# The first two conditioning sections of a decoder layer on TensorE instead of VectorE

### What does this kernel compute?

```python
cond = jax.nn.silu(c)                                    # (1, 1024)
mod = cond @ w_ada[i] + b_ada[i]                         # (1, 6 * 1024): 24 MB of weights for one row
sh1, sc1, g1, sh2, sc2, g2 = jnp.split(mod, 6, axis=-1)
h = modulate(x, norm_mix[i], sh1, sc1)                   # rms_norm(x) * gain * (1 + sc1) + sh1
y = dilated_mixture_attention(h, attn_w_in[j], attn_w_out[j])
x = x + g1[:, None, :] * y
h = modulate(x, norm_ffn[i], sh2, sc2)
x = x + g2[:, None, :] * conv_ffn(h, ffn_w_up[i], ffn_conv_w[i], ffn_conv_b[i], ffn_w_down[i])
return rms_norm(x, norm_final)
```

### What does the change do?

For sections 0 and 1 the eight elements of silu(c) become the stationary operand, one column at a time, and the strips move: 32 products with one row of output each, 512 columns wide. The two strips of a tile go to rows 0 and 64 of a bank, and the halves of a section to two banks. VectorE copies row 0, ScalarE row 64 into `acc`, which is cleared at the start; `sum_ada` and what follows are as before. VectorE, not GpSimd, scales `hT`. The other four sections stay on VectorE.

```diff
+FIRST = 2
+LAST_ADA = ("ada", FIRST - 1, KT // 2 - 1)
...
+        ada_bank = (banks[2:4], banks[6:8])
...
+            if kind == "ada" and name[1] < FIRST:
+                if name[2] == KT // 2 - 1:
+                    return [(ada_full, 2 * (name[1] + 1))]
+                return [(ada_used, (KT // 2 - 1) * name[1] + name[2] + 1)]
...
         def _(pool):
+            nc.gpsimd.memset(acc[:], 0.0).then_inc(zeroed, 1)
             nc.gpsimd.memset(q_diag[:], 0.0).then_inc(zeroed, 1)
-
-            pool.wait_ge(rstd_done, 1)
-            for k in range(KT):
-                nc.gpsimd.tensor_tensor(hT[:, k], hT[:, k], rstd, ALU.mult).then_inc(scaled, 1)
...
             def sum_ada(s):
                 bank = head_bank(ada_unit(s))
-                pe.wait_ge(acc_done, KT * (s + 1))
+                if s < FIRST:
+                    pe.wait_ge(ada_rows[0], 2 * (s + 1))
+                    pe.wait_ge(ada_rows[1], 2 * (s + 1))
+                else:
+                    pe.wait_ge(acc_done, KT * (s + 1 - FIRST))
...
+            def weigh_ada(s, i):
+
+                name = ("ada", s, i)
+                pairs = [(half, a) for half in range(2) for a in range(2)]
+                if name == LAST_ADA:
+                    pe.wait_ge(ada_in_half, 16)
+                    pairs.sort(key=lambda pair: pair[1])
+                else:
+                    arrived(pe, name)
+                for n, (half, a) in enumerate(pairs):
+                    if name == LAST_ADA and n == 2:
+                        arrived(pe, name)
+                    last = nc.tensor.matmul(ada_bank[s][half][E * a:E * a + 1, :], cond[:, 2 * i + a:2 * i + a + 1],
+                                            strips(name)[:, a, T * half:T * (half + 1)], start=i == 0, stop=i == KT // 2 - 1)
+                    if i == KT // 2 - 1 and a == 1:
+                        last.then_inc(ada_full, 1)
+                    elif n == 3:
+                        last.then_inc(ada_used, 1)
...
-            sum_ada(0)
-            sum_ada(1)
+            pe.wait_ge(cond_done, 1)
+            for s in range(FIRST):
+                for i in range(KT // 2):
+                    weigh_ada(s, i)
+                    if s > 0 and i == 0:
+                        sum_ada(s - 1)
+            sum_ada(FIRST - 1)
             first_half(0)
...
             for p in range(BP):
                 split_weights(0, 0, p)
+            for s in range(FIRST):
+                for half in range(2):
+                    act.wait_ge(ada_full, 2 * s + half + 1)
+                    nc.scalar.activation(acc[E:E + 1, s, T * half:T * (half + 1)], ada_bank[s][half][E:E + 1, :], ACT.Copy
+                                         ).then_inc(ada_rows[1], 1)
             act.wait_ge(gain_done, 1)
...
             dve.wait_ge(small_got, 16)
-            dve.wait_ge(cond_done, 1)
-            add_ada(0, 0)
-            add_ada(0, 1)
-
             dve.wait_ge(root_done, 1)
             dve.sem_inc(head_read, 1)
             nc.vector.reciprocal(rstd, rstd).then_inc(rstd_done, 1)
-            add_ada(0, 2)
-            add_ada(0, 3)
-            for i in range(KT // 2):
-                add_ada(1, i)
-            take_ada(0)
+            dve.wait_ge(rstd_done, 1)
+            for k in range(KT):
+                nc.vector.tensor_tensor(hT[:, k], hT[:, k], rstd, ALU.mult).then_inc(scaled, 1)
+
+            dve.wait_ge(zeroed, 4)
+            for s in range(FIRST):
+                for half in range(2):
+                    dve.wait_ge(ada_full, 2 * s + half + 1)
+                    nc.vector.tensor_copy(acc[0:1, s, T * half:T * (half + 1)], ada_bank[s][half][0:1, :]
+                                          ).then_inc(ada_rows[0], 1)
+                if s == 0:
+                    take_ada(0)
```

More of the change, by code:

```diff
@@ L105 @@
 STREAM = stream_order()
-LAST_ADA = ("ada", 1, KT // 2 - 1)
+FIRST = 2
+LAST_ADA = ("ada", FIRST - 1, KT // 2 - 1)
 PLACE = {name: i for i, name in enumerate(STREAM)}
@@ L290, in decoder_layer @@
         acc_done, gain_done = sem("acc_done"), sem("gain_done")
+        ada_used, ada_full, ada_rows = sem("ada_used"), sem("ada_full"), [sem("ada_rows_dve"), sem("ada_rows_act")]
         window_done, window_low, h_act, h_dve = sem("window_done"), sem("window_low"), sem("h_act"), sem("h_dve")
@@ L324, in after_use @@
             kind = name[0]
+            if kind == "ada" and name[1] < FIRST:
+                if name[2] == KT // 2 - 1:
+                    return [(ada_full, 2 * (name[1] + 1))]
+                return [(ada_used, (KT // 2 - 1) * name[1] + name[2] + 1)]
             if kind == "ada":
-                return [(acc_done, KT * name[1] + 2 * (name[2] + 1))]
+                return [(acc_done, KT * (name[1] - FIRST) + 2 * (name[2] + 1))]
             if kind == "q" or name[:2] == ("k", 0):
@@ L675, in _ @@
             bank = head_bank(NORM1)
-            pe.wait_ge(zeroed, 3)
+            pe.wait_ge(zeroed, 4)
             for k in range(0, KT, 2):
@@ L832, in _ @@
             act.wait_ge(head_full, NORM1 + 1)
-            act.wait_ge(zeroed, 3)
+            act.wait_ge(zeroed, 4)
             nc.scalar.activation(rstd, head[NORM1 % 2][:], ACT.Sqrt, bias=eps[:], scale=1.0 / D).then_inc(root_done, 1)
@@ L1042, in _, with add_ada @@
                 nc.vector.tensor_tensor(x_sq[:, k], x_sq[:, k], x_sq[:, k + 1], ALU.add).then_inc(x_paired, 1)
-            def add_ada(s, i, strip=None):
+            def add_ada(s, i, strip):
                 name = ("ada", s, i)
-                if i == 0 and s >= 2:
+                if i == 0:
                     dve.wait_ge(head_full, ada_unit(s - 2) + 1)
[L1049 to L1055, removed]
+                arrived(dve, name)
+                for a in (strip,):
                     k, src, dst = 2 * i + a, strips(name)[:, a], acc[:, s % 2]
@@ L1060, in add_ada @@
                     else:
-                        dve.wait_ge(acc_done, KT * s + k)
+                        dve.wait_ge(acc_done, KT * (s - FIRST) + k)
                         nc.vector.scalar_tensor_tensor(dst, src, scale, dst, ALU.mult, ALU.add).then_inc(acc_done, 1)
```

### Where does the old version spend its time?

The page is one execution under the profiler, slowest core; times in us unless marked ns, Lnnn a source line. Parts: engine busy times, 40 slices in busy tenths (PEclk is TensorE's granted clock), DMA queues, the critical chain, the costliest instruction groups (busy, mean ns, idle before and its releaser), DMA issues.

```text
span 442.2 us, 6967 instructions; the slowest of 8 cores (430.3 to 442.2 us)
## 1 busy us (share of the span) xinstructions
PE 362.0 (82%) x2794; PEld 317.7 (72%) x2794; DVE 259.5 (59%) x404; ACT 183.9 (42%) x378; POOL 142.1 (32%) x62
## 2 busy tenths in 40 slices
PE   1411489999998899899999979998679999977684
PEld 0111468989786789799788969992179999976362
DVE  1699952143878263831957650463352877897974
ACT  3302335254662644331634312412335766746902
POOL 0087507085766261844620000000000000458700
PEclk9855589999998699896999995999879999999968
DMA  8999999751798856858099089039979999995000
GB/s 236 327 346 308 345 339 341 257 186 42 250 305 265 278 170 223 293 180 285 8 311 347 4 281 309 9 123 305 337 285 307 316 328 329 344 345 222 0 0 24
DMA packets 15080, 105.11 MB, mean 238 GB/s; under 512 B 1668, under 2 KB 1992, under 8 KB 2504
## 3 DMA queue, kind: packets, MB, share of 16 engines
q1 hardware_dynamic: 14904, 104.58, 70.7%
q10 hardware_dynamic: 144, 0.09, 0.1%
HBM read 104.40 MB, written 0.26 MB: 237 GB/s over the span
## 4 chain that ended last, share of the span: by engine, by line
PE 63%; DVE 21%; DMA 7%; ACT 4%; issue 4%; SPq 0%; DVEq 0%; ACTq 0%
DVE acc L1062 8%; PE bank L737 7%; PE bank L646 7%; PE bank L511 7%; PE bank L523 7%; PE bank L540 5%; DMA ring<-in_ada 4%; PE bank L749 4%; PE bank L544 3%; DMA ring<-in_up 3%; DVE down_lo L1227 3%; PE bank L490 3%; PE bank L770 2%; PE bank L484 2%; PE bank L670 2%
## 5 line engine op out<-in xcount | busy, mean ns | idle before, releaser
L430 POOL TENSOR_TENSOR w_lo<-ring,w_hi 128x1024 fp32r<-128x1024 f32 x38 | 95.2, 2523 | 88.8 <-ACT w_hi L821 88.7
L436 POOL TENSOR_TENSOR down_lo<-ring,down_hi 128x1024 fp32r<-128x1024 f32 x11 | 29.4, 2688 | 166.2 <-ACT down_hi L974 166.2
L1062 DVE SCALAR_TENSOR_TENSOR acc<-ring,cond,acc 128x1024 f32<-128x1024 f32 x42 | 76.4, 1819 | 2.5 <-DMA ring<-in_ada 1.0
L821 ACT ACTIVATE w_hi<-ring 128x1024 fp32r<-128x1024 f32 x40 | 41.3, 1050 | 25.3 <-DMA ring<-in_q 25.2
L737 PE MATMUL bank<-ring,h 128*68 128x128 f32 x352 | 44.5, 283 | 1.4 <-DVE h L1265 1.4
L1116 DVE COPY fold<-bank 128x272 f32<-128x272 f32 (+1 forms) x40 | 19.6, 496 | 43.7 <-PE bank L511 33.7
L737 PEld LDWEIGHTS bank<-ring,h 128*68 128x68 f32 x352 | 41.2, 147 | 1.5 <-issue 1.5
L511 PE MATMUL bank<-q_diag,ring 128*128 128x136 f32 x256 | 36.6, 301 | 4.1 <-DVE fold L1116 2.0
L467 PE MATMUL bank<-ones,acc 128*128 128x1 f32 x96 | 17.5, 314 | 26.8 <-DVE acc L1062 15.7
L511 PEld LDWEIGHTS bank<-q_diag,ring 128*128 128x128 f32 x256 | 34.5, 208 | 5.4 <-issue 3.0
L467 PEld LDWEIGHTS bank<-ones,acc 128*128 128x128 f32 x96 | 17.5, 282 | 27.7 <-DVE acc L1062 16.5
(11 more groups left out here) (132 smaller groups left out, 610.2 us busy)
## 6 DMA issues: line engine op xcount, KB each, us to landing
ring<-in_ada SPq DMA_DIRECT2D x23, 1024.0 KB, 13.1
ring<-in_up SPq DMA_DIRECT2D x22, 1024.0 KB, 8.5
ring<-in_q SPq DMA_DIRECT2D x12, 1024.0 KB, 15.6
ring<-in_k SPq DMA_DIRECT2D x12, 1024.0 KB, 10.2
ring<-in_v SPq DMA_DIRECT2D x12, 1024.0 KB, 8.9
ring<-in_down SPq DMA_DIRECT2D x11, 1024.0 KB, 9.2
ring<-in_wo SPq DMA_DIRECT2D x4, 1024.0 KB, 13.3
hT<-in_slots SPq DMA_DIRECT2D x2, 1024.0 KB, 8.5
```

The source lines that it names most:

```text
L430: nc.gpsimd.tensor_tensor(w_lo[:, :, at], set_strip(b, s, p), w_hi[:, :, at].bitcast(F32), ALU.subtract).then_inc(w_lo_done, 1)
L436: nc.gpsimd.tensor_tensor(down_lo[:, f % DOWN_RING], strips(("down", f // 2))[:, f % 2], down_hi[:, f % DOWN_RING].bitcast(F32), ALU.subtr ...
L821: nc.scalar.activation(w_hi[:, :, P * p:P * (p + 1)], set_strip(b, s, p), ACT.Copy).then_inc(w_hi_done, 1)
L1062: nc.vector.scalar_tensor_tensor(dst, src, scale, dst, ALU.mult, ALU.add).then_inc(acc_done, 1)
```

### What were the times without the change?

| | |
|---|---|
| time, three runs | 441.74 us median (440.26 to 441.99) |
| profiled execution, span of the slowest core (core 5) | 442.2 us |
| spans of all cores in it | 430.3 to 442.2 us |
| busy, share of the span | PE 82%, DVE 59%, ACT 42%, POOL 32% |
| chain that ended last | PE 63%, DVE 21%, DMA 7%, ACT 4%, issue 4% |
| lines of that chain | DVE acc L1062 8%, DMA ring<-in_ada 4%, DMA ring<-in_up 3% |
| HBM | 104.40 MB read, 237 GB/s over the span |

### Did it help?

Run time went up by 1.3%.

| | before | changed |
|---|---|---|
| time, median | 441.39 us (440.26 to 441.99, 4 runs) | 446.23 us (445.55 to 448.6, 4 runs) |
| ratio | | 1.0127, interval 1.0091 to 1.0163 |
| profiled execution, span of the slowest core | 442.2 us (core 5) | 444.4 us (core 7) |
| spans of all cores in it | 430.3 to 442.2 us | 437.3 to 444.4 us |
| chain: DVE, DMA | 21%, 7% | 15%, 10% |

On the chip of the first three experiments every core had a granted clock of 0.81 of 2.4 GHz for 17 to 66 us in the traced executions, in stretches of full work too (core 7 of the kernel with the copies moved, 78 to 91 us: all 13 us busy); in the traces of the other two chips the granted clock is 1.2 or 2.4 GHz and nothing between.

What follows compares the result with a forecast made beforehand. VectorE's sums of conditioning strips bound the kernel up to the first query projection; copies to 47.1 us, sum to 50.7, three pairs to 58.7, then row copies, splits and gain put windows 9.1 late: 450.8 us, 446 to 456.

Steps and rivals of the forecast that it cites:

- The copies cannot start before the splits end, and TensorE waits with three pairs left.: Section 0's ScalarE row copies, behind splits ending 45.92 us, end at 47.1; TensorE waits with three of eight strip pairs unmultiplied.
- The sum at the low clock takes 3.54 us.: TensorE's sum of section 0, after the row copies, takes 3.54 us at the low clock, ending at 50.7 us.
- Three pairs of strips take about 8 us, their halves overlapped.: TensorE's three pairs behind the sum, 2.2 to 3.9 us each, take about 8 us with the clock rising, to 58.7.
- VectorE's two low splits take 1.22 us each once GpSimd is idle.: VectorE's two splits, 6.49 us against GpSimd before, come behind the row copies, alone, at about 1.22 us each.
- The windows start 9.1 us late.: The windows, after row copies, splits and gain, start near 62.1 us instead of 53.02, 9.1 us later.
- Nearly all of this reaches the end.: From the windows on TensorE sets the chain in unchanged order, so nearly all of the 9.1 us reaches the end.
- The way to end not slower: the overlap at full clock costs only 5 us and the feed-forward gives that back.: Rival: halves overlapped at full clock cost only 5 us, feed-forward strip waits return it, 441.5 us; within 0.5%, chance 0.06.

Runs made afterwards that it cites:

- the first three experiments: Changed kernel with ScalarE's copies ahead of the splits, 441.57 us; with section 0's sum behind all products, 448.16; kernel before with seven delaying VectorE multiply-adds, 457.86.

### Why the prediction named the cause and made the loss too large

The prediction was 450.8 us, 9.1 above the kernel before; measured were 446.23 us, beside 441.39.

The main cause of the slowdown is an order, not the products: ScalarE copies the row of section 0 only behind the splits of the first query weights, whose strips land at 39 to 46 us, and TensorE, which takes its program in order, has the sum of section 0 in front of the last three pairs of section 1. In the changed kernel TensorE stood still for 19.3 us at that sum, and the first windows of the attention started at 62.25 instead of 53.45 us on the median core. With the four copies alone moved ahead of the splits they started at 44.35 us and the kernel took 441.57 us, beside 447.33 of the kernel before on that chip.

- *The copies cannot start before the splits end, and TensorE waits with three pairs left.* Right. The prediction put the end of the copies at 47.1 us; on the slowest core it was 49.2, since the strips landed 2.2 us later there than on the core that had been read.
- *The sum at the low clock takes 3.54 us.* Right, 3.54. From 34.8 us on, after TensorE had stood still since 30.0, the granted clock was 1.2 GHz. At 2.4 GHz the same sum took 1.92: the wait cost not only its length.
- *Three pairs of strips take about 8 us, their halves overlapped.* 8.22 us, right by luck. At 2.4 GHz one pair, eight records of 512 columns, took 1.88 us: two records began together every 0.43 us, where those of the output projection, of the same width and all into the same rows of a bank, began one by one every 0.43 (the 0.49 us a record that the prediction used is a mean with some at 1.2 GHz in it). So the overlap was full, better than the rate of 37 against 65 ns it was taken from, and the last pair overlapped as the others did; the low clock, which held until 58.7 us, used that up, 8.22 us instead of 3 x 1.88 = 5.6. Two errors cancel.
- *VectorE's two low splits take 1.22 us each once GpSimd is idle.* 2.34 for both.
- *The windows start 9.1 us late.* 8.8 at the median of the cores, 7.0 to 11.2 on single ones.
- *Nearly all of this reaches the end.* This is the step that failed, for the slowest core on this chip. 1.27% of 441.39 us is 5.6 us (4.0 to 7.2), and the slowest cores of the two profiled executions lie only 2.2 us apart. The step took what lies behind the windows as fixed, by the chain of one core, the slowest. But cores with the same program had ended at 430 to 442 us before, and the slowest were those with the most time at 1.2 GHz: 61 to 62 us behind the windows on three of the four late cores, 46 to 48 on the four quick ones. In the changed kernel all eight had 39 to 50 us. So its slowest core ended 3.7 us above the mean of the eight, that of before 6.6, and the mean itself came 5.1 us later (6.2 over the four timed executions), not 9: behind the windows it had 43.9 us at 1.2 GHz instead of 52.7. In the slowest core's two slow stretches behind 130 us the granted clock was 0.88 and 0.86 of 2.4 GHz before, 0.92 and 0.91 in the changed kernel in nearly the same work. Whether the change did that or it fell so is not shown, as of the kernel before one execution alone was traced on this chip. What speaks for chance is another chip, where the same change cost 1.0168 (1.011 to 1.0226), 7.4 us of 441, its mean end came 8.9 us later, and its cores had 31 to 55 us at 1.2 GHz behind the windows. There a plain delay of nearly the same length in the old kernel, with nothing else changed, cost 1.0188 (1.0086 to 1.0291), the same within the intervals, and its mean end came 8.8 us later. So on the average core the step held there, nearly one for one; what it left out is that the slowest of eight cores, whose low-clock time scatters, need not move with the average.
- *The way to end not slower: the overlap at full clock costs only 5 us and the feed-forward gives that back.* The overlap was full but the clock was not, and the feed-forward's first wait for its strips was 13.57 us on the chain instead of 14.22: it gave back 0.65.

### What carries over to other kernels?

Before work is moved to another engine, follow each program in order and ask what stands ahead of the new small step there: two copies of half a microsecond, placed behind a wait for weights, made a kernel 1.3% slower that is 5.8 us quicker than the old one with the copies in front (on another chip). Where an engine takes its program in order, put what can run first; a sum that waits should not stand ahead of products that need not. And where the slowest of eight cores is the metric, look at the spans of all cores, and at their mean beside the slowest, before an early delay is carried to the end: here cores with one program lay 12 us apart, and a delay that came through nearly whole in the mean on one chip moved the slowest core on another by little more than half.

### What did the runs show of the hardware?

Two products of one output row each, into rows 0 and 64 of a bank, ran side by side at full rate: 8 records of 512 columns in 1.88 us at 2.4 GHz, two beginning together every 0.43 us. In the output projection at the same clock, where all go into the same rows, one begins every 0.43 us. The timelines of the two, kernel before and changed kernel:

```profile
300.39 10.52 PE L702 MATMUL bank<-ring,oT 128*68 128x512 f32 x24 [1.69 <-DVE oT L1197]
...
24.62 1.88 PE L491 MATMUL bank<-ring,cond 128*1 128x512 f32 x8 [1.42 <-DMA ring<-in_ada]
```

The Trainium skill, "TensorE: Matmul & The Clock Gate", section "Why this matters for your kernels", says of small outputs that each should be put at its own group of PSUM partitions, so that they run at once, and gives 2.38 times for three; the traces here agree, with 2.0 times for two. Where the last pair had to wait for its second strip between the products into row 0 and those into row 64 (the copies moved ahead), nothing overlapped: from 35.27 us its records began one by one, every 0.43 us.

Idle TensorE was expensive twice. In the changed kernel it stood still from 30.03 to 49.36 us, and the granted clock was 1.2 GHz from 34.8 to 58.7 us. The sum and the three pairs behind the wait took 3.54 and 8.22 us, against 1.92 and 5.6 at 2.4 GHz: by this estimate the clock makes 4.2 us of the windows' delay.

VectorE's windows, one tensor and two columns of scalars, took 6.62 us instead of 2.53 when GpSimd's splits ran beside them (the copies moved ahead, core 7). On each of the eight cores exactly two of the eight operations were long, 2.5 us, about the length of a split (2.3 to 2.6); the others took 0.45 to 0.48. The Trainium skill, "SBUF — State Buffer", section "SBUF: two separate sides", says that VectorE and GpSimd share a pair of ports which one of them holds for a whole instruction, where VectorE's has two inputs in SBUF or runs in a mode that uses both ports. The slowdown agrees with it; whether these windows, which have one tensor input, run in such a mode, no run here shows.
